# Three-way weight sums made from two-way sums on chip, with a new VectorE and ScalarE order in the block steps

## The diff under test

- The weight sums: P7's slot is loaded with quarter 2, and the slots of P6 and P5 with quarter 3 (two loads in place of one broadcast load to three slots). One accumulating transfer adds quarter 0 to P7 and quarter 2 to P5; a second adds the finished sum of P7 to P6 on chip, in place of a transfer of 512 KB that added quarter 3 from HBM to P6 and P5.
- `round_w` of slots P7, P6, P5 waits for those sums (`s_a2`) and no longer for the last addition (`s_a3`); `rest_w` of these slots, which overwrites the raw data, waits for `s_a3` itself.
- In `step` VectorE and ScalarE have another order.
- The first block step of a layer has its own order on TensorE, VectorE and ScalarE (`first_step`, with `FIRST` for the count of products), and the work ahead of it and after the last step is reordered to match.

```diff
             def add_second(q, x, i0, i):
                 if x == 0:
-                    pool.wait_ge(s_w2[q], 16 * c + 16 + 16 * i)
-                    pool.dma_start(slots(q, P7, P7 + 2), quarter(q, 0, i0, i, 2), accum_op=ALU.add).then_inc(s_a2[q], 16)
+                    pool.wait_ge(s_w2[q], 32 * c + 32 + 32 * i)
+                    w = A["w_quarters"][L, q][bass.ds(i0 - PLAIN + i, 1), 0:4:2, :, :].rearrange("o b p n -> p (o b) n")
+                    pool.dma_start(WSR[q][:, P7:P5 + 1:2].rearrange("p s k n -> p s (k n)"), w, accum_op=ALU.add)\
+                        .then_inc(s_a2[q], 16)
                 else:
                     pool.wait_ge(s_a2[q], 32 * c + 16 + 32 * i)
-                    pool.dma_start(slots(q, P6, P6 + 2), quarter(q, 3, i0, i, 2), accum_op=ALU.add).then_inc(s_a2[q], 16)
+                    pool.dma_start(slots(q, P6, P6 + 1), slots(q, P7, P7 + 1), accum_op=ALU.add).then_inc(s_a2[q], 16)
...
             def load_second(q, i0, i):
-                sp.dma_start(slots(q, P7, P5 + 1), quarter(q, 2, i0, i).to_broadcast([128, 3, KH * 128]))\
+                sp.dma_start(slots(q, P7, P7 + 1), quarter(q, 2, i0, i)).then_inc(s_w2[q], 16)
+                sp.dma_start(slots(q, P6, P5 + 1), quarter(q, 3, i0, i).to_broadcast([128, 2, KH * 128]))\
                     .then_inc(s_w2[q], 16)
...
             def rest_w(g, q, i0, i):              # VectorE
                 v.wait_ge((wh1, wh2, wh3)[g], quartets(L, i0, q, i))
+                if g == 1:
+                    v.wait_ge(s_a3[q], 16 * sets(L, i0, 0) + 16 * i)
...
             def round_w(g, q, i0, i):             # ScalarE
+                elif g == 1:
+                    act.wait_ge(s_a2[q], 32 * c + 32 * i)
                 else:
                     act.wait_ge(s_a3[q], 16 * c + 16 * i)
...
-            def step(i0, i, first=False, final=False):     # VectorE
+            def step(i0, i, final=False):
                     block22(1, p, i)
                     add_half(8, n - 1, i)
                     add_half(9, n - 1, i)
-                    rest_w(1, 0, i0, i)
-                    add_half(10, n - 1, i)
-                    add_half(11, n - 1, i)
-                    rest_w(2, 0, i0, i)
-                    rest_down(0, n, i)
-                    add_half(12, n - 1, i)
-                    rest_w(0, 1, i0, i)
-                    add_half(13, n - 1, i)
-                    block21(1, p, i)
-                    rest_down(1, n, i)
+                rest_w(0, 1, i0, i)
+                rest_down(0, n, i)
+                add_half(10, n - 1, i)
+                rest_down(1, n, i)
+                add_half(11, n - 1, i)
+                rest_w(1, 0, i0, i)
+                add_half(12, n - 1, i)
+                add_half(13, n - 1, i)
+                rest_w(2, 0, i0, i)
+                block21(1, p, i)
...
-            def step(i0, i, first=False, final=False):     # ScalarE
-                    round_w(1, 0, i0, i)
-                    round_w(2, 0, i0, i)
-                    round_down(0, n, i)
-                    round_w(0, 1, i0, i)
-                    round_down(1, n, i)
-                    value_taps(i0 - 1, i)
+            def step(i0, i, final=False):
+                round_w(1, 0, i0, i)
+                first_copy(0, i0, i, False)
+                round_down(1, n, i)
+                round_w(2, 0, i0, i)
+                value_taps(i0 - 1, i)
...
+            def first_step():                     # TensorE: P1 P2 of gate, P1 P2 of value, then the gate's others
+                multiply(0, P1, X1, A_G, True)
+                multiply(0, P2, X2, C_B, True)
+                multiply(1, P1, X1, A_V, True)
+                multiply(1, P2, X2, C_B, True)
+                multiply(0, P6, X6, A_G, False)
...
+                for h in range(10):
+                    down_half(h, PLAIN - 1, 0)
```

More of the change, by code:

```diff
@@ L549, in bank @@
             return (b + 2 * ((U_F[L] + 5 + 12) % 4)) % 8
+        FIRST = {1: 1, 2: 2, 8: 3, 9: 4, 5: 5, 6: 6, 7: 7, 10: 8, 11: 9, 12: 10, 13: 11, 14: 12}
         def position(L, i0, p, i):
-            if i0 == PLAIN and p <= 2:
-                return PRODUCTS * L + p
+            if i0 == PLAIN:
+                return PRODUCTS * L + FIRST[p] + 14 * i
             if i0 == NIT:
@@ L626, in end_of_values, with step @@
                 multiply(1, P4, X4, B_V, False)
-            def step(i0, i, first=False, last=False):
+            def first_step():
+                i0 = PLAIN
+                g, v = quartets(L, i0, 0, 0), quartets(L, i0, 1, 0)
+                pe.wait_ge(wl1, g)
+                pe.wait_ge(free, u0 + 14)
+                pe.wait_ge(b_lo, NB * L + 1)
+                multiply(0, P1, X1, A_G, True)
+                pe.wait_ge(free, u0 + 16)
+                pe.wait_ge(b_lo, NB * L + 2)
+                multiply(0, P2, X2, C_B, True)
+                pe.wait_ge(wl1, v)
+                pe.wait_ge(free, u0 + 17)
+                multiply(1, P1, X1, A_V, True)
+                pe.wait_ge(c11, g)
+                multiply(1, P2, X2, C_B, True)
+                pe.wait_ge(copy1, g)
+                pe.wait_ge(wl2, g)
+                pe.wait_ge(b_lo, NB * L + 3)
+                multiply(0, P6, X6, A_G, False)
+                pe.wait_ge(b_lo, NB * L + 4)
+                multiply(0, P7, X7, B_G, True)
+                pe.wait_ge(copyv, g)
+                pe.wait_ge(b_lo, NB * L + 5)
+                multiply(0, P5, X5, A_G, False)
+                pe.wait_ge(wl3, g)
+                pe.wait_ge(copy7, g)
+                pe.wait_ge(b_lo, NB * L + 6)
+                multiply(0, P4, X4, B_G, False)
+                pe.wait_ge(c22, g)
+                pe.wait_ge(b_lo, NB * L + 7)
+                multiply(0, P3, X3, A_G, False)
+                pe.wait_ge(copy1, v)
+                pe.wait_ge(wl2, v)
+                multiply(1, P6, X6, A_V, False)
+                multiply(1, P7, X7, B_V, True)
+                pe.wait_ge(copyv, v)
+                multiply(1, P5, X5, A_V, False)
+                for h in range(10):
+                    down_half(h, PLAIN - 1, 0)
+            def step(i0, i, last=False):
                 g, v = quartets(L, i0, 0, i), quartets(L, i0, 1, i)
@@ L632, in step @@
                 pe.wait_ge(wl1, g)
[L633 to L637, removed]
-                multiply(0, P1, X1, A_G, True)
[L639 to L646, removed]
@@ L647, in step @@
-                multiply(0, P2, X2, C_B, True)
[L648 to L655, removed]
+                pe.wait_ge(c12, g - 2)
+                multiply(0, P1, X1, A_G, True)
+                down_half(10, n - 1, i)
@@ L656, in step @@
+                down_half(11, n - 1, i)
+                pe.wait_ge(c11, v - 2)
+                multiply(0, P2, X2, C_B, True)
+                down_half(12, n - 1, i)
+                down_half(13, n - 1, i)
+                end_of_values(i0 - 1, i)
+                down_half(14, n - 1, i)
+                down_half(15, n - 1, i)
+                pe.wait_ge(c22, v - 2)
+                multiply(1, P3, X3, A_V, False)
                 pe.wait_ge(copy1, g)
                 pe.wait_ge(wl2, g)
-                if first:
-                    pe.wait_ge(b_lo, NB * L + 3)
@@ L660, in step @@
                 multiply(0, P6, X6, A_G, False)
[L661 to L664, removed]
+                pe.wait_ge(c21, g - 2)
                 multiply(0, P7, X7, B_G, True)
                 pe.wait_ge(copyv, g)
-                if first:
-                    pe.wait_ge(b_lo, NB * L + 5)
                 multiply(0, P5, X5, A_G, False)
                 pe.wait_ge(wl1, v)
[L671 to L674, removed]
+                pe.wait_ge(c12, v - 2)
@@ L679, in step @@
                 pe.wait_ge(copy7, g)
-                if first:
-                    pe.wait_ge(b_lo, NB * L + 6)
                 multiply(0, P4, X4, B_G, False)
@@ L686, in step @@
                 pe.wait_ge(c22, g)
-                if first:
-                    pe.wait_ge(b_lo, NB * L + 7)
                 multiply(0, P3, X3, A_G, False)
@@ L698, in step @@
                     down_half(5, n, i)
-                if not first:
-                    pe.wait_ge(c21, v - 2)
+                pe.wait_ge(c21, v - 2)
                 multiply(1, P7, X7, B_V, True)
@@ L713, in ffn_pe @@
             down(9, 0, [YH[:, 0, :], YH[:, 1, :]], [YL[:, 0, :], YL[:, 1, :]])
-            step(PLAIN, 0, first=True)
+            first_step()
             with pe.Fori(0, NS_STEPS - 2) as i:
@@ L888, in plain_steps, with gate_states @@
                 add_x(v, 2, u0 + 11)
-                conv_taps(3, 3, 1, 0)
                 add_x(v, 3, u0 + 12)
[L891 to L894, removed]
+                rest_w(0, 1, PLAIN, 0)
+                for m in range(4, 8):
+                    add_x(v, m, u0 + 9 + m)
                 rest_w(1, 0, PLAIN, 0)
[L896 to L907, removed]
-            def step(i0, i, first=False, final=False):
[L910 to L915, removed]
```

(179 more changed lines are left out.)

## The program it belongs to

```python
D_MODEL, SEQ, DEC_BATCH, DEC_SEQ, D_FF, CONV_W = 1024, 512, 8, 16, 2816, 3

def conv_ffn(h, buf, w_up, conv_w, conv_b, w_down):
    T = h.shape[1]
    u = h @ w_up
    ue = jnp.concatenate([buf.astype(u.dtype), u], axis=1)
    c = ue[:, 0:T] * conv_w[0]
    for j in range(1, CONV_W):
        c = c + ue[:, j:j + T] * conv_w[j]
    c = c + conv_b
    g, val = jnp.split(c, 2, axis=-1)
    y = (jax.nn.silu(g) * val) @ w_down
    return y, ue[:, -(CONV_W - 1):]

def trunk(...):
    ...
    for layer in range(DEPTH):
        ...
        x = x + y
        y, b = conv_ffn(rmsnorm(x, norm_ffn[layer]), ffn_buf[layer], ffn_w_up[layer], ...)
        x = x + y
```

## Baseline

| what | value |
|---|---|
| time, median of 3 runs | 1477.88 us (1471.53 to 1479.44) |
| the profiled execution's own time | 1483.6 us |
| its span in the trace | 1481.9 us |
| TensorE (PE) busy | 1409.5 us, 95% of the span |
| VectorE (DVE) busy | 1028.0 us, 69% |
| ScalarE (ACT) busy | 673.5 us, 45% |
| GpSimd (POOL) busy | 276.8 us, 19% |
| mean granted TensorE clock | 0.977 |
| HBM read | 174.44 MB |
| `rest_w` (L835): idle of VectorE before it | 92.0 us, 91.9 of it ended by ScalarE's `round_w` (L1058) |
| `round_w` (L1058): idle of ScalarE before it | 46.4 us, all ended by a DMA between on-chip buffers |

### One profiled run, no edit

How to read it: one execution, slowest core, us unless ns; L and a number is a source line. 1 busy time by engine, 2 the same in 40 slices (tenths; PEclk the granted TensorE clock), 3 DMA queues, 4 the chain that set the end, 5 groups by cost and what they waited for, 6 DMA issues and landing times.

```text
span 1481.9 us, 25906 instructions
## 1 busy us (share of the span) xinstructions
PE 1409.5 (95%) x9705; PEld 1359.3 (92%) x9705; DVE 1028.0 (69%) x1655; ACT 673.5 (45%) x1193; POOL 276.8 (19%) x328
## 2 busy tenths in 40 slices
PE   7999999999899999999999999999999999999998
PEld 6999998999899999999998986999899999999997
DVE  4368786558967677677777757349867866777675
ACT  5155454334534444444445349234534544444445
POOL 1013220221111111112100124121211211211103
PEclk9999999999999999999999999999999999999999
DMA  6422333422668777777734210222667777777712
GB/s 225 145 64 80 118 102 106 158 101 67 169 154 189 172 165 165 175 171 170 159 104 111 91 54 2 70 86 77 145 156 185 171 175 173 186 166 187 166 39 103
DMA packets 135768, 196.32 MB, mean 132 GB/s; under 512 B 12278, under 2 KB 77100, under 8 KB 135420
## 3 DMA queue, kind: packets, MB, share of 16 engines
q1 hardware_dynamic: 110816, 148.05, 31.4%
q0 software_dynamic: 24768, 47.19, 19.5%
q10 hardware_dynamic: 108, 0.03, 0.0%
HBM read 174.44 MB, written 11.95 MB: 126 GB/s over the span
## 4 chain that ended last, share of the span: by engine, by line
PE 52%; DMA 19%; DVE 12%; issue 10%; ACT 4%; POOL 2%; DVEq 0%; ACTq 0%; POOLq 0%; SPq 0%
PE ps L414 16%; DMA w_sums_raw<-in_w_quarters_dram 12%; PE ps L618 10%; PE ps L2443 8%; DMA w_sums_raw<-w_sums_raw 6%; PE ps L610 4%; PE ps L425 4%; ACT w_sums_hi L1058 2%; DVE w_sums_lo L835 2%; DVE x_res L859 2%; DVE conv_out L785 1%; DVE conv_out L782 1%; POOL w_sums_raw L1243 1%; DVE x_res L538 1%; DVE x_sums_lo L830 1%
## 5 line engine op out<-in xcount | busy, mean ns | idle before, releaser
L618 PE MATMUL ps<-x_sums_hi,w_sums_hi 128*128 128x320 f32 x1008 | 319.0, 316 | 15.3 <-DVE w_sums_lo L835 4.8
L618 PE MATMUL ps<-x_sums_hi,w_sums_lo 128*128 128x320 f32 x1008 | 317.7, 315 | 0.0
L618 PE MATMUL ps<-x_sums_lo,w_sums_hi 128*128 128x320 f32 x1008 | 317.1, 315 | 0.0
L610 PE MATMUL ps<-gated_hi,d_hi 128*128 128x320 f32 x576 | 183.3, 318 | 34.5 <-DVE x_res L859 34.5
L835 DVE TENSOR_TENSOR w_sums_lo<-w_sums_raw,w_sums_hi 128x1024 fp32r<-128x1024 f32 (+1 forms) x108 | 151.1, 1399 | 92.0 <-ACT w_sums_hi L1058 91.9
L618 PEld LDWEIGHTS ps<-x_sums_hi,w_sums_hi 128*128 128x128 f32 x1008 | 194.1, 193 | 19.5 <-DVE x_res L538 5.0
L618 PEld LDWEIGHTS ps<-x_sums_lo,w_sums_hi 128*128 128x128 f32 x1008 | 194.8, 193 | 0.0
L618 PEld LDWEIGHTS ps<-x_sums_hi,w_sums_lo 128*128 128x128 f32 x1008 | 194.6, 193 | 0.0
L610 PE MATMUL ps<-gated_lo,d_hi 128*128 128x320 f32 x576 | 180.4, 313 | 0.0
L610 PE MATMUL ps<-gated_hi,d_lo 128*128 128x320 f32 x576 | 180.0, 313 | 0.0
L1027 ACT ACTIVATE conv_out<-up_rows,conv_taps 128x656 f32<-128x656 f32 x88 | 82.4, 936 | 196.7 <-DVE up_rows L852 107.0
(11 more groups left out here) (305 smaller groups left out, 2841.8 us busy)
## 6 DMA issues: line engine op xcount, KB each, us to landing
w_sums_raw<-in_w_quarters_dram SPq DMA_DIRECT2D x72, 512.0 KB, 4.6
w_sums_raw<-in_w_quarters_dram POOLq DMA_DIRECT2D x72, 512.0 KB, 6.5
w_sums_raw<-in_w_quarters_dram SPq DMA_DIRECT2D x36, 768.0 KB, 5.0
d_raw_in_lo<-in_ffn_w_down_dram SPq DMA_DIRECT2D x80, 256.0 KB, 2.9
w_raw<-in_gla_w_in_dram SPq DMA_DIRECT2D x12, 1024.0 KB, 6.1
w_sums_raw<-w_sums_raw POOLq DMA_DIRECT2D x36, 256.0 KB, 4.5
w_raw<-in_ffn_w_up_dram SPq DMA_DIRECT2D x8, 1024.0 KB, 5.1
seq_states<-in_state_gla_dram SPq DMA_DIRECT2D x4, 1024.0 KB, 5.3
```

Of the source, the lines that this page charges most:

```text
L610: mm = pe.matmul(PS[:, b, 0:HALF], wt[:, k, 128 * m:128 * m + 128], y[:, k, f * HALF:(f + 1) * HALF], start=(k == 0 and a == 0), stop=(k = ...
L618: mm = pe.matmul(PS[:, bank(L, b), 0:HALF], w[q][:, slot, k, :], o[:, x, k, :], start=(start and k == 0 and a == 0), stop=(k == KH - 1 and ...
```

## A guess before measuring

TensorE was taken to bound the block steps, losing one PSUM bank wait per step. Gains of 28 (waits) + 12 (clock) + 4 (first steps) = 44 us gave 1434 us, range 1416 to 1462 us.

## On the chip

Run time went down by 3.9%.

The changed kernel takes 1418.02 us (median of 3 runs, 1417.21 to 1421.36) against 1477.88 us: 59.9 us less; the ratio of the mean times is 0.9611, with a 95% interval of 0.9561 to 0.9661. The profiled execution of before had taken 1483.6 us, so the two spans lie further apart (1481.9 and 1415.1 us, 66.8 us) than the medians.

The account below looks back on a forecast made before the run.

Parts of the forecast that it names:

- TensorE sets the pace, VectorE is late and not overloaded: Block steps: TensorE busy 281 and 286 of 300 us, VectorE only 215 and 221, late by standing 5.78 us.
- The subtraction put behind the two additions that TensorE waits for: Gate's sums in block steps: additions 10 and 11 go ahead of the low-part subtraction; several us of slack replace the wait.
- 28 of 33.7 us of waits would go: Down-projection halves waiting for a PSUM bank VectorE has not emptied, 14 times: about 28 of 33.7 us go.
- 12 us from the clock: Work after TensorE's waits runs at a lower clock, losing some 15 us; some 12 us of it return.
- 2 us from each first step: Each layer's first block step gains about 2 us by starting with products whose operands are ready.
- The wait moved to the value's sums or the run of halves: Rival: wait reappears at value's low part or ten halves, plus 0.7 us in 14 steps: about 1488 us; slower 0.06.

## Afterwards

### Why the prediction was right, and where a term was off

The forecast was 1434 us with a range of 1416 to 1462 us; 1418.02 us lies in it, 2 us from its fast end. The gain was 59.9 us where the sum had 28 + 12 + 4 = 44 us: the mechanism was right, and two terms were too small.

**Main cause.** In 13 of the 16 block steps after each layer's first, TensorE had stood 1.6 to 3.3 us for a PSUM bank, 33.3 us together, because VectorE's additions that empty the banks were queued behind a subtraction that waited for ScalarE and a chain of accumulating transfers. The change removes all of these waits, and with them the mean granted clock rises from 0.977 to 0.992. This was shown from both sides. Taking the wait away on the old kernel by new weight sums alone, with the old orders, brought the time from 1480.7 to 1434.82 us. Putting a wait of 2.5 to 4.0 us back into each of the 16 steps of the changed kernel, and nothing else, took 1478.57 us, as much as the kernel before. That wait was a third larger than the removed one (42.5 against 33.3 us), so the run shows what such a wait costs and not that this one is the whole gain: by the first run it is worth 45.9 us, and by the second, in proportion, some 47 us (an estimate: 60.5 us more, times 33.3 / 42.5) of the 59.9 us. For the other 13 us or so the traces have smaller waits that are gone (1.8 us for a low part of the sums in each layer's last step, 0.3 us for a copy of ScalarE in 8 steps) and shorter first steps; no run separates them.

The kernel before held the same evidence in itself. Where TensorE had to wait, VectorE stood 5.0 to 6.7 us ahead of the subtraction. In two steps of the second layer VectorE stood only 3.20 us; TensorE did not wait for a bank there, and the steps took 39.8 and 39.3 us where the others took 41 to 44 us:

```profile
1275.67 1.76 DVE L835 TENSOR_TENSOR w_sums_lo<-w_sums_raw,w_sums_hi 128x1536 fp32r<-128x1536 f32 x1 [3.20 <-ACT w_sums_hi L1058]
```

**TensorE sets the pace, VectorE is late and not overloaded.** Right. VectorE's busy time did not fall (1028.0 us before, 1032.8 after), its instructions only stand elsewhere; a step now takes 38.7 us with TensorE busy throughout. The Trainium skill, "PSUM — Partial Sum Buffer", section "Engine vs sequencer instructions", states that the queues of ScalarE, VectorE and GpSimd are strictly first in, first out. The trace of before agrees: the two additions whose products TensorE had begun by 513.78 us started at 518.56 us, behind a subtraction that had been waited for 5.78 us.

**The subtraction put behind the two additions that TensorE waits for.** Right that it suffices as part of the new orders, but it was one of several ways. The new sums alone on the old order took 1434.82 us; the new orders, first step and semaphore waits with the old sums 1429.29 us; letting ScalarE round one addition earlier, and nothing else, 1449.84 us. The three overlap: the gains of 45.9, 51.4 and 30.9 us (against 1480.7 us for the kernel before, measured beside them) cannot be added, since each takes away the same wait. The order without the other parts was not run.

**28 of 33.7 us of waits would go.** Low: of the 14 waits counted there, the 13 behind the subtraction all went, 33.3 us. TensorE's waits for those additions went from 34.5 to 2.6 us over the whole kernel; what is left are 0.6 us after each layer's last step, as before, and 0.7 us in each first step, which is new.

**12 us from the clock.** Too small. It had been read from two windows of 300 us at 0.97 and 0.98, which gave a loss of 15 us in all. The mean clock over the whole span, 0.977, stands for 34 us lost (an estimate: 1481.9 x 0.023), and 0.992 for 11 us (1415.1 x 0.008): 23 us came back between the two traces, and TensorE's busy time fell by 25.6 us. The windows left out the first and last steps, where the clock fell too (0.91 from 400 to 420 and from 760 to 780 us), and two decimals are coarse for this. The trace of before is of an execution some 6 us slower than its median; 13 other executions of that kernel had mean clocks of 0.977 to 0.984, the middle one 0.982, and by that some 15 us came back. So the term measured 15 to 23 us where the sum had 12. With the wait put back into the changed kernel the busy time rose by 17.3 us, so most of this term hangs on waits like that one.

**2 us from each first step.** Right in number, but partly by luck. From the first product to the second step's first addition on VectorE (`block11`), the first layer went from 55.3 us (391.4 to 446.67) to 52.9 us (389.8 to 442.72), the second from 56.5 to 54.8 us. The reason given, products whose operands are ready, gave little: the first steps' own waits went from 4.9 to 4.3 us in the first layer and rose from 3.4 to 4.6 us in the second. The two waits of before (2.2 us, and 2.7 or 1.2 us) were replaced by one of 2.5 or 2.8 us ahead of P4, 1.1 us for the low part of the down weights and 0.7 us for a bank in the run of ten halves. The rest is the clock in the first layer (0.97 to 1.00 in that stretch), and in the second a bank wait of 2.6 us that belongs to the main cause.

**The wait moved to the value's sums or the run of halves.** This other way out did not come true: TensorE's waits for low parts of sums fell from 4.8 to 1.2 us, and the run of halves costs the 1.8 us per layer just named.

### What to carry to other kernels

Before asking whether an engine is busy, look at what stands at the head of its queue when another engine waits for it: an instruction that waits for a transfer holds back small, ready work behind it. Work can be put ahead of it, or the transfer can be made to end earlier; here new orders with earlier rounding, and a shorter chain of transfers, each took away nearly the whole wait. If several repairs act on one wait, their gains overlap; measure each alone before adding them up. And on TensorE a repeated wait of 2 to 3 us is to be priced with what the matmuls behind it lose to the clock: where such a wait was added in each step, 42.5 us of waits came with 17 us of slower matmuls.

### What was not expected of the hardware

The same wait did not always cost clock. In the changed kernel with one wait more on TensorE in each step (1478.57 us), 14 of these waits lasted 2.46 us; after 8 of them the matmuls ran on at the full rate, one each 0.147 us, as after the one that ended at 519.48 us. After the other 6 the rate fell for a while. The one that ended at 602.21 us looked like this (timeline of TensorE; then windows of the stretch, with the clock ahead of the last two numbers):

```profile
602.21 0.39 PE L620 MATMUL ps<-x_sums_hi,w_sums_hi 128*128 128x320 f32 x1 [2.46 <-DVE w_sums_lo L855]
...
603.61 0.36 PE L620 MATMUL ps<-x_sums_hi,w_sums_hi 128*128 128x320 f32 x1
603.77 0.47 PE L620 MATMUL ps<-x_sums_lo,w_sums_hi 128*128 128x320 f32 x1
604.03 0.47 PE L620 MATMUL ps<-x_sums_hi,w_sums_lo 128*128 128x320 f32 x1
...
606.97 0.39 PE L612 MATMUL ps<-gated_lo,d_hi 128*128 128x320 f32 x1
607.20 0.31 PE L612 MATMUL ps<-gated_hi,d_lo 128*128 128x320 f32 x1
```

```profile
597.00:604.00 7.00, 4.54 (x30) 4.31 (x29) 4.66 (x6) 1.90 (x3) 1.20 (x1) 0.98 0.48 137
604.00:611.00 7.00, 7.00 (x39) 7.00 (x39) 3.09 (x5) 0.94 (x1) 0.89 (x1) 0.78 0.76 171
```

From 603.77 to 606.97 us the matmuls run at the lower of the two levels (1.2 instead of 2.4 GHz), 12 of them at 0.267 us apiece: 1.4 us lost. Steps with such a dip lasted 42.7 to 42.9 us, steps without 41.4 us. This dip begins 1.5 us after the work has resumed, so it is easily put down to the instructions that it hits. In the kernel before, 8 of the 13 waits of 1.6 to 3.3 us were followed by such a dip. Where only ScalarE's rounding was let go one addition earlier (1449.84 us), with waits of 0.2 to 1.4 us in ten steps, the mean clock was 0.988 to 0.991. What decides whether a wait is followed by a dip stays open.
